# Two stages of a two-layer block on one core: the activation operands of the first products moved by 128 bytes in on-chip memory

**Profile.** One profiled execution on the slowest core, in us unless ns is written; L12 is line 12 of the kernel. 1 busy time (PEld: TensorE's weight loads), 2 busy tenths in 40 slices (PEclk: granted clock), 3 DMA queues, 4 the chain that ended last, 5 costly groups with the idle time before them and its releaser, 6 DMA issues.

```text
span 881.6 us, 18440 instructions
## 1 busy us (share of the span) xinstructions
PE 871.6 (99%) x7310; PEld 850.9 (97%) x7310; DVE 725.3 (82%) x1169; ACT 571.6 (65%) x845; POOL 1.9 (0%) x9
## 2 busy tenths in 40 slices
PE   8999999999999999999999999999999999999997
PEld 7999989999999999999999999899999999999996
DVE  6788999899989899898887999988788985555554
ACT  7858466675696787654446789677776664444542
POOL 0000000000000000000000000000000000000000
PEclk9999999999999999999999999999999999999999
DMA  8856456566775789989985476744455666666541
GB/s 305 284 195 232 147 161 196 169 191 222 257 256 183 259 291 335 321 292 345 333 332 169 154 227 209 212 154 138 150 166 172 190 195 193 194 195 196 188 158 48
DMA packets 59046, 189.87 MB, mean 215 GB/s; under 512 B 8641, under 2 KB 11089, under 8 KB 58833
## 3 DMA queue, kind: packets, MB, share of 16 engines
q1 hardware_dynamic: 58816, 188.69, 64.6%
q10 hardware_dynamic: 144, 0.00, 0.0%
HBM read 186.57 MB, written 1.05 MB: 213 GB/s over the span
## 4 chain that ended last, share of the span: by engine, by line
PE 90%; ACT 4%; DVE 4%; issue 1%; DMA 1%; SPq 0%; DVEq 0%; ACTq 0%
PE bank L1084 27%; PE bank L1087 27%; PE bank L1086 27%; ACT whi L2024 1%; PE bank L1057 1%; PE bank L1056 1%; PE bank L1055 1%; DMA H<-in_xT 1%; DVE wlo L1129 1%; PE bank L1018 0%; PE bank L1025 0%; PE bank L1021 0%; DVE mqk L1550 0%; PE bank L884 0%; PE bank L759 0%
## 5 line engine op out<-in xcount | busy, mean ns | idle before, releaser
L1129 DVE TENSOR_TENSOR wlo<-raw,whi 128x1024 fp32r<-128x1024 f32 x291 | 353.4, 1220 | 84.8 <-ACT whi L2024 84.0
L2024 ACT ACTIVATE whi<-raw 128x1024 fp32r<-128x1024 f32 x291 | 304.9, 1056 | 179.0 <-PE bank L1087 173.2
L1084 PE MATMUL bank<-Alo,whi 128*128 128x256 f32 x1328 | 371.6, 280 | 0.0
L1086 PE MATMUL bank<-Ahi,wlo 128*128 128x256 f32 x1328 | 367.7, 277 | 0.0
L1087 PE MATMUL bank<-Ahi,whi 128*128 128x256 f32 x1328 | 367.7, 277 | 0.0
L1084 PEld LDWEIGHTS bank<-Alo,whi 128*128 128x128 f32 x1328 | 249.4, 188 | 2.8 <-issue 2.6
L1087 PEld LDWEIGHTS bank<-Ahi,whi 128*128 128x128 f32 x1328 | 250.0, 188 | 0.0
L1086 PEld LDWEIGHTS bank<-Ahi,wlo 128*128 128x128 f32 x1328 | 249.5, 188 | 0.4 <-issue 0.2
L1086 PE MATMUL bank<-Fhi,wlo 128*128 128x256 f32 (+1 forms) x320 | 88.9, 278 | 0.0
L1087 PE MATMUL bank<-Fhi,whi 128*128 128x256 f32 (+1 forms) x320 | 88.9, 278 | 0.0
L1084 PE MATMUL bank<-Flo,whi 128*128 128x256 f32 x256 | 70.8, 277 | 0.0
(11 more groups left out here) (437 smaller groups left out, 1381.3 us busy)
## 6 DMA issues: line engine op xcount, KB each, us to landing
raw<-in_stream SPq DMA_DIRECT2D x298, 512.0 KB, 4.3
arows<-in_ada SPq DMA_DIRECT2D x64, 384.0 KB, 5.1
TB<-in_TB SPq DMA_DIRECT2D x1, 1536.0 KB, 7.1
a8r<-a SPq DMA_DIRECT2D x16, 64.0 KB, 3.9
out<-H SPq DMA_DIRECT2D x4, 256.0 KB, 2.9
bc<-in_bc SPq DMA_DIRECT2D x1, 896.0 KB, 5.5
H<-in_xT SPq DMA_DIRECT2D x1, 512.0 KB, 7.9
mats<-in_mats SPq DMA_DIRECT2D x1, 449.0 KB, 7.1
```

Source lines behind the costliest of these rows:

```text
L1084: pe.matmul(os[j], wh, xl, start=k == 0 and (wide or j == 0), stop=False, skip_group_check=not wide)
L1086: pe.matmul(os[j], wl, xh, start=False, stop=False, skip_group_check=not wide)
L1129: v.tensor_tensor(wlo[:, s % NHL, :], raw[:, s % NRAW, :], whi[:, s % NHL, :].bitcast(F32), ALU.subtract).then_inc(*lo_v.up(s))
L2024: a.activation(whi[:, s % NHL, :], raw[:, s % NRAW, :], ACT.Copy).then_inc(*hi.up(s))
```

**Starting point.**

| what | value |
|---|---|
| median of three runs | 882.71 us |
| the profiled execution, its own time | 882.94 us |
| its span in the trace | 881.6 us |
| TensorE matmuls, busy | 871.6 us (99%), 7310 matmuls |
| TensorE weight loads, busy | 850.9 us (97%) |
| VectorE busy | 725.3 us (82%) |
| ScalarE busy | 571.6 us (65%) |
| TensorE's share of the chain that ended last | 90% |
| granted TensorE clock, mean | 0.998 |

**Reference program.**

```python
xn = rms_norm(h, norm1_g[i])
proj = jnp.einsum('bsd,dk->bsk', xn, w_in[i])
(sg_u, sg_v, g_q, g_k, g_v, g_r, g_a, a_q, a_k, a_v, c_a, c_g) = jnp.split(proj, cuts, axis=-1)
y_a = spatial_gating(...)          # from sg_u, sg_v
y_b = gated_linear_attention(...)  # from g_*
y_c = band_chunk_attention(...)    # from a_*
y_d = conformer_conv(...)          # from c_*
merged = jnp.zeros_like(h)
for n, y in enumerate((y_a, y_b, y_c, y_d)):
    gate = jax.nn.sigmoid(jnp.einsum('bsd,de->bse', xn, w_gate[i, n]) + b_gate[i, n])
    merged = merged + gate * jnp.einsum('bsk,kd->bsd', y, w_branch[i, n])
h = h + jnp.einsum('bsd,de->bse', merged, w_out[i])
...        # then a feed-forward part, and a second block of the same kind
```

**Change tried.** Tiles are laid out one behind the other in each partition. Before, all six Y tiles lie together, and each begins 64 bytes past a multiple of 512. After it, `Yhi0` and `Ylo0` come first, at the same remainder; then follow a gap of 128 bytes, the four tiles `Yhi1`, `Yhi2`, `Ylo1`, `Ylo2` (now 192 bytes past a multiple of 512) and a gap of 384 bytes. What follows keeps its remainder, 512 bytes further on. No instruction is added, removed or moved.

```diff
-        Yhi = [s1(f"Yhi{i}", [128, 4, T], F32R) for i in range(3)]
-        Ylo = [s1(f"Ylo{i}", [128, 4, T], F32R) for i in range(3)]
+        Y0 = [s1(f"Y{of}0", [128, 4, T], F32R) for of in ("hi", "lo")]
+        s1("gap9", [128, 32])
+        Yhi = Y0[0:1] + [s1(f"Yhi{i}", [128, 4, T], F32R) for i in (1, 2)]
+        Ylo = Y0[1:2] + [s1(f"Ylo{i}", [128, 4, T], F32R) for i in (1, 2)]
+        s1("gap10", [128, 96])
```

**Outcome.** New time over old: 1.0027, so close to no change.

The kernel after the change took 884.83 us, the median of ten runs (883.67 to 885.22); the kernel before, beside it, 882.24 us (881.91 to 1461.05). The ratio is 1.0027, with a 95% interval of 1.0018 to 1.0036: slower by 2.6 us, and 0.2 us above the upper end of the predicted range. In the later comparisons a few runs of the kernel before and of three others lay 6 to 7 us above the rest; the medians hardly feel it, but the intervals there are wide, and small differences are read from the traces.

A forecast was written before the change was run, and what follows sets the result against it. TensorE was taken as the bound where the change acts. Of a possible gain of 1.3 us and cost of 2.2 us it expected neither, or a small part of the gain: 882.4 us, range 880.8 to 884.6.

The forecast's parts named there:

- TensorE sets the end, and only the step between matmuls can move it: First products, branches and wo: matmuls follow without idle time, so only the distance between their starts can change the end.
- Nothing in the rows says that 192 differs from 64 in either role: Moved tiles, stationary in v, gv, gk or moving in br1, br2, wo: the new remainder was expected to change nothing or little.
- the moving role: Moved tiles as moving operands in br1, br2 and wo: 384 matmuls, 113.3 ns each for 24 steps in wo.
- the first products could gain up to 1.3 us: In v, gv and gk: if all 4.8% went, 96 matmuls would save 11 ns each and 48 would save 6 ns.
- The gap of 5.7 ns between the first products and wo: For 256 columns, 119.0 ns as stationary operands against 113.3 ns as moving ones; 4.8%, said to bound the placement's worth.
- the moving reads could cost 5.7 ns in each of 384 matmuls: In br1, br2 and wo: the new remainder could take 5.7 ns more in each moving read, costing 2.2 us.
- The strongest way to a slower end: Moving reads lose their 5.7 ns while the first products gain nothing, which gives 884.9 us.

**Why the prediction was wrong.**

**The cause.** The change made TensorE's matmuls start further apart, and nothing else. What sets the distance is where its two operands, activations and weights, lie against each other. The weights begin 128 bytes past a multiple of 512. With the activations at 64, which is 64 bytes short of the weights, a matmul of 256 columns starts 113.3 ns after the one ahead of it in most of the kernel (the fast step); at 192, which is 64 bytes past the weights, it mostly takes 117.8 ns (the slow step). This was shown with all operands, not only those of the change, beside a kernel before of 881.4 or 881.1 us: with all activations at 192 the kernel took 902.4 us; with all activations at 192 and the weights moved by the same 128 bytes it took 881.1 us; with the activations left at 64 and the weights alone moved to 0 it took 903.3 us. In the change itself four tiles of activations went from one side of the weights to the other, and 140 triples more than before (a triple is the three matmuls of one product, low by high, high by low, high by high) ran at the slow step, 13.4 ns each, 1.9 of the 2.3 us between the two traces (2.6 us between the medians).

**TensorE sets the end, and only the step between matmuls can move it: right.** The matmuls and their number stayed, and TensorE was idle for 10.0 us of the span before and for 10.6 us after; the bulk of the loss is their distance.

**"Nothing in the rows says that 192 differs from 64 in either role; a weight load is hidden behind the columns of the matmul before it. I expect neither": wrong.** This is the step that failed. The load overlaps the columns, but where it reads from is not without effect on them: at both steps matmuls and loads are each busy for all of a window of 150 us, and one step is 4.5 ns longer. The forecast of 882.4 us, with nothing lost, rested on this sentence. The Trainium skill, on its page TensorE: Matmul & The Clock Gate, in the section Step-by-step: what each phase is for, points the same way: "Loading the next tile's weights doesn't steal SBUF read bandwidth from the running matmul." The measurements decide against taking this to mean that the load costs the matmul nothing: the same loads and matmuls take 881 or 902 us by the distance of their operands alone. Whether it is read bandwidth that is lost, no trace shows.

**The two steps stood in the trace before the change and were overlooked.** The prediction took the 113.3 ns of wo for the step of the moving role. The group of the products at 669 to 692 us, in the kernel before, has the same shape and neighbours:

```profile
L1087 PE MATMUL bank<-Mhi,whi 128*128 128x256 f32 x64 | 18.0, 281 | 0.0
```

and its weight loads:

```profile
L1087 PEld LDWEIGHTS bank<-Mhi,whi 128*128 128x128 f32 x64 | 12.3, 192 | 0.0
```

These products take 117.8 ns a step, and their mean is 281 ns, where the same matmuls of `Yhi` have 276; the loads take 192 ns in place of 188. The loads are no sure mark, though: with the weights alone moved to 0 the same products are as slow, and these loads take 187 ns. A second step for the same shape was there to be asked about.

**That the first products could gain up to 1.3 us from the new place of their stationary operands: wrong in its sign, and the products behind them were left out.** The gap of 5.7 ns between the first products and wo was read as a fault of their placement that the change might mend. In gv the step grew from 229.2 to 233.3 ns, 0.2 us over its 48 matmuls; in gk it shrank by less than a nanosecond. The gap came of setting gv, which ran at its fast step, beside gk: with 113.3 ns for 256 columns and 229.2 for 512 as the fast step, 117.8 and 233.3 as the slow one, 272 columns would take 120.6 or 125.0 ns, an estimate from these four, and gk took 125.9 before and 125.2 after. So gk looks slow in both, and gv had nothing to gain. The larger loss lies behind them: with the first products' operands alone at 192 the stretch from gk to av took 1.41 us more, because the products that follow, with their own operands where they were, kept the slow step from 37 to 93 us, while before the change they fell into the fast one after the first triple. That kernel took 882.74 us, 1.66 us above one with two such sets of tiles, for the first products and for the later ones, both at 64 (881.08 us).

**That the moving reads could cost 5.7 ns in each of 384 matmuls, 2.2 us: the sign was right, the size of the term too large, and it was taken for the unlikely side.** What costs is not the remainder 192 in itself, as the term had it, but its distance from the weights. In the products br1, br2 and wo, 114 of the 128 triples were slow after the change, at 4.5 ns a matmul, 1.5 us; with 24 triples of the gate product behind br1, which kept the step, the moving role at 192 alone cost 1.81 us up to the end of wo. It then got 1.13 us back, since two later products that read no moved tile, `ple` and `pg` at 468 to 499 us, fell into the fast step. With the moving tiles alone at 192 the kernel took 881.71 us, 0.63 us above the one with both sets at 64. The strongest way to a slower end was put at 884.9 us and the kernel took 884.83 us; that the two agree is chance, since that way had the first products at no loss and nothing given back.

**What to carry to other kernels.**

When TensorE runs without gaps, compare the distance between the starts of matmuls of one shape in all the stretches where that shape runs: two values for one shape at the same granted clock mean that something other than the columns sets the step. Where such a kernel streams two tiles against each other, the offset between the two in their partitions is worth a trial of a few gaps, because it costs no instruction, and the worse of two offsets cost 21 us on 881 here. Expect a moved tile to change products that don't read it, and count the slow stretches in the trace rather than the median alone when the difference is of the order of a microsecond.

**What the runs showed of the hardware.**

- Matmuls of 256 columns in a steady stream have two steps, 113.3 and 117.8 ns, both at the granted clock of 1.00 (2.4 GHz). The Trainium skill's page TensorE: Matmul & The Clock Gate, in its section Back-to-back issue gap, gives the columns over 2.4 GHz plus 2.5 ns for an isolated gap, which would be 109.2 ns, an estimate from that page. The traces here show 4 ns more at best and 9 ns more at the slow step.
- A step, once taken up, is kept, apart from single triples, while the stream runs on with one moving tile, and often beyond. In the kernel before, the product pg ran 63 triples at the slow step and the product wo2 64, at the distance at which most others are fast. Where the stream of the kernel after passes without a gap from a tile 64 bytes short of the weights to a moved one (at br1, br2 and wo), it goes over to the slow step at once; on the way back it is fast again after one triple behind br2 and behind wo, but behind br1 the next 24 triples stay slow. At 64 bytes short of the weights either step can last; at 64 bytes past them 1812 triples (all activations at 192) and 1947 (the weights alone at 0) of some 2040 were slow.
- The sign goes by activations and weights, not by moving and stationary. In gv, where the weights move, the activations 64 bytes short of them gave 229.2 ns a step before the change and 229.0 with all tiles moved by 128 bytes; 64 bytes past them gave 233.3 with all activations at 192 and 233.3 with the weights alone at 0.
- Stretches whose steps agree repeat to a hundredth of a microsecond: ff1 and most of ff2 took 172.62 us before and after the change, and in the kernels with one role at 192. The way to the start of gk does not: it took from 30.86 to 32.07 us. Three products of the second block, pm, pa and wo2, took one of two lengths, 39.68 or 38.2 us, without regard to the change. Such a flip is large enough to hide or to double an effect of the size studied here.
- What collides is not visible in a trace. That the distance between the operands decides is shown for the distances of -64 and +64 bytes; other distances, whether the pattern repeats every 256 or every 512 bytes, and how the step of one product is handed to the next, stay open.
